# Gated DeltaNet inversion: transposed copies of E by 32x32 block transposes of VectorE

### What does this kernel compute?

```python
m_kk = jnp.where(strict, jnp.einsum('nbhid,nbhjd->nbhij', kb, kc) * decay, 0.0)
a_mat = m_kk + jnp.eye(L, dtype=m_kk.dtype)
rhs = jnp.concatenate([vc * bc[..., None], kb * jnp.exp(gam)[..., None]], axis=-1)
sol = lax.linalg.triangular_solve(a_mat, rhs, left_side=True, lower=True, unit_diagonal=True)
w_v, w_k = sol[..., :DV], sol[..., DV:]
```

### What does the change do?

The base copy is made by `turn_base`, one VectorE transpose over all nine chunks, placed after `sample_state`; the copies after levels 3 and 4 by `turn_blocks`, one VectorE transpose for each third, placed right after the masks of their level. A VectorE transpose turns every 32x32 block in its place. E is made of diagonal blocks of 8, 16 and 32 at these points. The copy after level 5 (blocks of 64) stays on TensorE and ScalarE. The slots of the removed transposes leave the bank order.

```diff
@@ -823,6 +823,7 @@
             NEXT = {AK_: (H_B - 1, 4), AQ_: (H_B, 1), AV_: (H_B, 2)}
             S8, NB8 = 8, P // 8
             LOW = 3
+            BLOCKED = 5
 
             def dense(j):
                 return [("dense", j, g) for g in range(NG)]
@@ -836,20 +837,20 @@
             def order(nxt):
                 slots = thirds("p1") + dense(Q_) + [("rep", 0), ("rep", 1)] + dense(V_)[:2] + normed(Q_) + dense(V_)[2:]
                 if nxt:
-                    slots += dense(K_)[:1] + thirds("e0") + dense(K_)[1:] + dense(Z_)[:1] + thirds("kt", "p2")
+                    slots += dense(K_) + dense(Z_)[:1] + thirds("kt", "p2")
                     slots += dense(Z_)[1:2] + thirds("vt") + dense(Z_)[2:]
                 else:
-                    slots += dense(Z_)[:1] + thirds("e0") + dense(Z_)[1:] + thirds("kt", "p2", "vt")
+                    slots += dense(Z_) + thirds("kt", "p2", "vt")
                 for l in range(LOW, LEVELS):
                     slots += [("z", l, t) for t in range(3)] + [("e", l, t) for t in range(3)]
-                    slots += [("d", l, t) for t in range(3)] if l < LEVELS - 1 else []
+                    slots += [("d", l, t) for t in range(3)] if BLOCKED <= l < LEVELS - 1 else []
                     slots += normed(K_) if nxt and l == LOW else []
                 return slots + thirds("wk") + ([] if nxt else dense(AK_) + dense(AQ_) + dense(AV_))
 
             scan = [(n, c) for c in range(NCH) for n in (("u", "s", "o") if c < NC else ("u", "o", "s0", "s1"))] + \
                    [("turn", t) for t in range(3)]
             early = dense(Q_) + dense(V_) + dense(Z_)[:2] + normed(Q_) + thirds("p1") + dense(Z_)[2:] + dense(K_)[:2]
-            early += [("rep", 0), ("rep", 1)] + dense(K_)[2:] + thirds("e0", "kt", "p2", "vt")
+            early += [("rep", 0), ("rep", 1)] + dense(K_)[2:] + thirds("kt", "p2", "vt")
             early += order(True)[order(True).index(("z", LOW, 0)):]
             FB = Banks(psum[0:3], dense(K_), sem, "b_first")
             KB0 = Banks(psum[6:8], normed(K_), sem, "b_first_norm")
@@ -929,6 +930,7 @@
                 gl = event("b_gl_ready")
                 dx, dt = event("b_exponents", 3), event("b_decays", 3)
                 diag, base, e0 = event("b_at_diagonal", 6), event("b_base", 3), event("b_e0")
+                e0t, et = event("b_e0_turned"), event("b_e_turned", 3 * (BLOCKED - LOW))
                 subst = event("b_substituted", 1 + 2 * (S8 - 1))
                 masked = event("b_masked_ready")
                 um, sgl = event("b_um_ready"), event("b_ss_decayed")
@@ -1227,12 +1229,18 @@
 
                         def level(h, l):
                             for t in range(3):
+                                needs = []
                                 if l == LOW:
                                     wait(pe, diag, h, 2 * t + 2)
-                                of_chunks(h, ("z", l, t), AT, DM, [("e0", t) if l == LOW else ("d", l - 1, t)], n=parts(t))
+                                    wait(pe, e0t, h, 1)
+                                elif l <= BLOCKED:
+                                    wait(pe, et, h, 3 * (l - 1 - LOW) + t + 1)
+                                else:
+                                    needs = [("d", l - 1, t)]
+                                of_chunks(h, ("z", l, t), AT, DM, needs, n=parts(t))
                             for t in range(3):
                                 of_chunks(h, ("e", l, t), Z, E, [("z", l, t)], n=parts(t))
-                            if l < LEVELS - 1:
+                            if BLOCKED <= l < LEVELS - 1:
                                 for t in range(3):
                                     of_chunks(h, ("d", l, t), E, None, [("e", l, t)], transpose=True, n=parts(t))
 
@@ -1251,8 +1259,6 @@
                                 woven(h, K_, 0, h, 3, steps)
                             else:
                                 woven(h, Z_, 0, h, 3, steps)
-                            wait(pe, e0, h, 1)
-                            turned(h, "e0", E)
                             for g in range(1, NG):
                                 whole(h, K_ if nxt else Z_, g, h, 3)
                             if scan:
@@ -1302,8 +1308,6 @@
                                 whole(0, K_, g, 0, 4)
                             replicated(0)
                             whole(0, K_, 2, 0, 4)
-                            wait(pe, e0, 0, 1)
-                            turned(0, "e0", E)
                             turned(0, "kt", KN)
                             wait(pe, kn, 0, 2)
                             products(0, "p2", KN, QN)
@@ -1489,10 +1493,6 @@
                                 out_scale(h - 1)
                             if nxt:
                                 copy_out(h, K_, 1)
-                            if scan:
-                                SB.read(act, h - 1, ("s1", NC))
-                            for t in range(3):
-                                evict(h, ("e0", t), DM)
                             if nxt:
                                 copy_out(h, K_, 2)
                             wait(act, kn, h, 2)
@@ -1570,8 +1570,6 @@
                             silu(0, V_, VS)
                             copy_out(0, K_, 2)
                             first_tap(0, 1, K_)
-                            for t in range(3):
-                                evict(0, ("e0", t), DM)
                             read(act, 0, ("p2", 2))
                             silu(1, K_, KN)
                             read(act, 0, ("vt", 2))
@@ -1725,6 +1723,20 @@
                                 ins = dve.tensor_tensor(E[:, c * L:c * L + L].rearrange("p (b i) -> p b i", i=S8),
                                                         over_chunks(X8[:, c, :], NB8), BO[:].rearrange("p (b i) -> p b i", i=S8), ALU.mult)
                             ins.then_inc(e0.sem, 1)
+
+                        def turn_base(h, scan):
+
+                            if scan:
+                                SB.read(dve, h - 1, ("s1", NC))
+                            wait(dve, e0, h, 1)
+                            dve.transpose(DM[:], E[:]).then_inc(e0t.sem, 1)
+
+                        def turn_blocks(h, l):
+
+                            for t in range(3):
+                                n = parts(t)
+                                taken(dve, h, ("e", l, t))
+                                dve.transpose(third(DM, t)[:, 0:n * L], third(E, t)[:, 0:n * L]).then_inc(et.sem, 1)
 
                         def keys(h, scan):
                             if scan:
@@ -1802,6 +1814,7 @@
                                 new_taps(h + 1)
                             if scan:
                                 sample_state(h - 1)
+                            turn_base(h, scan)
                             last_states(h)
                             unit(h, Q_, QN)
                             if scan:
@@ -1817,11 +1830,13 @@
 
                         def rest(h, nxt, last):
                             level(h, LOW)
+                            turn_blocks(h, LOW)
                             if nxt:
                                 taken(dve, h, ("vt", 2))
                                 exponents(h + 1)
                                 split(h + 1, 2, h, last)
                             level(h, LOW + 1)
+                            turn_blocks(h, LOW + 1)
                             level(h, LOW + 2)
                             level(h, LOW + 3)
                             if nxt:
@@ -1868,6 +1883,7 @@
                         split(1, 1, 0, Z_)
                         substitute(0)
                         expand(0)
+                        turn_base(0, False)
                         for i in range(1, W):
                             conv(1, K_, i)
                         keys(0, False)
```

### What does the profiler show before the change?

The page is one execution under the profiler, slowest core; times in us unless marked ns, Lnnn a source line. Parts: engine busy times, 40 slices in busy tenths (PEclk is TensorE's granted clock), DMA queues, the critical chain, the costliest instruction groups (busy, mean ns, idle before and its releaser), DMA issues.

```text
span 2706.9 us, 40709 instructions
## 1 busy us (share of the span) xinstructions
PE 2596.5 (96%) x16287; PEld 2534.3 (94%) x16287; DVE 1157.1 (43%) x1943; ACT 648.2 (24%) x1352; POOL 621.8 (23%) x317
## 2 busy tenths in 40 slices
PE   7899999999998999995999999999999999999997
PEld 6889999999998899995899999999999999999897
DVE  5856556555652344344411415543133132234434
ACT  5645545455552211111100000010010010010112
POOL 2421212212111111120321323432212212113421
PEclk9999999999999999998999999999999999999998
DMA  4212112212201332553411312111111111111211
GB/s 155 82 46 74 40 58 74 57 34 73 62 20 41 107 52 79 98 73 32 129 40 46 112 41 91 59 47 47 40 46 47 44 43 47 40 47 40 74 37 66
DMA packets 235321, 165.31 MB, mean 61 GB/s; under 512 B 23211, under 2 KB 222443, under 8 KB 235151
## 3 DMA queue, kind: packets, MB, share of 16 engines
q1 hardware_dynamic: 216374, 154.69, 20.3%
q10 hardware_dynamic: 18832, 8.95, 2.3%
HBM read 135.84 MB, written 27.76 MB: 60 GB/s over the span
## 4 chain that ended last, share of the span: by engine, by line
PE 50%; DVE 1%; issue 1%; POOL 0%; ACT 0%; DMA 0%; DVEq 0%; ACTq 0%
PE bank L235 44%; PE bank L247 4%; PE bank L2699 1%; PE bank L2736 0%; DVE hlo L2863 0%; DVE hhi L2860 0%; POOL t_w_lo L222 0%; PE bank L2611 0%; DMA t_w_raw<-in_w_in_dram 0%; DVE hraw L3007 0%; DVE t_x L2929 0%; POOL hlo L2569 0%; DVE hlo L2996 0%; DVE hlo L2994 0%; PE bank L2730 0%
## 5 line engine op out<-in xcount | busy, mean ns | idle before, releaser
L235 PE MATMUL bank<-hhi,c_lo 128*128 128x384 f32 (+1 forms) x1344 | 475.5, 354 | 13.3 <-POOL c_lo L222 7.0
L222 POOL TENSOR_TENSOR t_w_lo<-t_w_raw,t_w_hi 128x1024 fp32r<-128x1024 f32 x112 | 271.1, 2421 | 924.1 <-DVE t_w_hi L217 924.1
L235 PE MATMUL bank<-hhi,c_hi 128*128 128x384 f32 (+1 forms) x1344 | 442.2, 329 | 0.0
L235 PE MATMUL bank<-hlo,c_hi 128*128 128x384 f32 (+1 forms) x1344 | 442.0, 329 | 0.0
L235 PE MATMUL bank<-t_rhi,t_w_lo 128*128 128x384 f32 (+1 forms) x1248 | 408.1, 327 | 2.7 <-issue 2.7
L235 PE MATMUL bank<-t_rhi,t_w_hi 128*128 128x384 f32 (+1 forms) x1248 | 407.8, 327 | 0.0
L235 PE MATMUL bank<-t_rlo,t_w_hi 128*128 128x384 f32 (+1 forms) x1248 | 407.5, 327 | 0.0
L235 PE MATMUL bank<-hhi,t_w_lo 128*128 128x384 f32 (+1 forms) x1224 | 399.8, 327 | 2.2 <-POOL t_w_lo L222 2.2
L235 PE MATMUL bank<-hhi,t_w_hi 128*128 128x384 f32 (+1 forms) x1224 | 400.0, 327 | 0.0
L235 PE MATMUL bank<-hlo,t_w_hi 128*128 128x384 f32 (+1 forms) x1224 | 399.7, 327 | 0.0
L235 PEld LDWEIGHTS bank<-hhi,c_lo 128*128 128x128 f32 x1344 | 254.9, 190 | 18.6 <-POOL c_lo L222 7.5
(11 more groups left out here) (373 smaller groups left out, 3579.9 us busy)
## 6 DMA issues: line engine op xcount, KB each, us to landing
b_w_raw<-in_w_in_dram SPq DMA_DIRECT2D x36, 512.0 KB, 4.0
t_w_raw<-in_w_up_dram SPq DMA_DIRECT2D x32, 512.0 KB, 3.9
t_w_raw<-in_w_down_dram SPq DMA_DIRECT2D x32, 512.0 KB, 3.8
a_w_raw<-in_w_in_dram SPq DMA_DIRECT2D x20, 512.0 KB, 5.3
t_w_raw<-in_w_in_dram SPq DMA_DIRECT2D x16, 512.0 KB, 3.7
b_gam<-ROWS_B SPq DMA_DIRECT2D x8, 576.0 KB, 5.1
b_kb<-ROWS_B SPq DMA_DIRECT2D x8, 576.0 KB, 3.4
b_eg<-ROWS_B SPq DMA_DIRECT2D x8, 576.0 KB, 4.4
```

What stands on the lines that cost most here:

```text
L222: pool.tensor_tensor(self.lo[j % 2][:, 0:kt, :], self.raw[j % self.rs][:, 0:kt, :], self.hi[j % 2][:, 0:kt, :], ALU.subtract).then_inc(sel ...
L235: ins = pe.matmul(out, a[:, k, :], b[:, k, :], start=(start and k == 0 and i == 0), stop=(stop and k == kt - 1 and i == 2))
```

### What were the times without the change?

| | |
|---|---|
| median of three runs | 2710.37 us (2708.34 to 2710.51) |
| span of the profiled execution, first to last instruction | 2706.9 us |
| TensorE busy (matmul) | 2596.5 us, 96% of the span |
| VectorE busy | 1157.1 us, 43% |
| ScalarE busy | 648.2 us, 24% |
| GpSimd busy | 621.8 us, 23% |
| mean granted TensorE clock | 0.983 |
| products with E as the stationary side and the eviction of them, first to last | 161.1 to 845.5 us |

### What was expected?

TensorE was taken to set the pace where the change acts. The first head loses about 1 us, six gain 0.3 to 1, the last about 2.7: 3.5 to 7.7 us gained, so 2705 us, range 2696 to 2713.

### Did it help?

The kernel needs nearly the same time, 0.49% more.

The changed kernel is slower: 2724.72 us (median of four runs, 2721.46 to 2727.82) against 2709.36 us (four runs, the three of the table above and one more, 2708.18 to 2710.51); ratio 1.0049, 95% interval 1.0037 to 1.0061. The profiled execution took 2727.33 us, its span is 2725.6 us, its mean granted clock 0.976 (before 0.983).

What follows compares the result with a forecast made beforehand.

Steps and rivals of the forecast that it cites:

- What the change takes off the critical path: Base transposes and two sets of level transposes leave TensorE: at best about 3 x 0.95 us per head, 23 us; little reaches the end.
- net gain of 0.2 us in the levels of a loop head: Second changed level gains about 0.9 us per head; after the first, masks start 0.7 us late instead of 0.95 us early.
- The removed base transposes: Nine full transposes per head leave TensorE, about 0.95 us at best; in six heads most of it was expected lost.
- The last head: Head without exponents, expected to gain about 2.7 us.
- The price of a VectorE block transpose: Estimated from a 128x1088 product of 1.28 us: 1.3 us for 1152 columns, 0.45 us for a third.
- The feared half rate: Block transpose of fp32 at 2.6 us base, 0.9 us a third: about 1.5 us per head, near 2720 us; slower overall 0.19.
- The chain: Base transpose delays q's normalisation 1.3 us, then queries' scaling, store, keys, TensorE's banks; six heads lose most of 0.95 us.
- The first head: Head expected to lose about 1 us.

### Why was the prediction wrong?

Forecast were 2705 us and a small gain; measured were 2724.72 us and a loss of 0.49%. The main cause of the measured outcome: the base transpose on VectorE (1.37 us) delays the normalisation of q and with it the scaled queries; SyncE waits for those before it issues the store of the previous head's output; the keys (VectorE's scaled copies of what TensorE's K transposes left in PSUM) overwrite the stored buffer and wait for the store to land; and TensorE's next projection waits for the PSUM bank that the keys read. That cost 15.9 us in the six loop heads, and another 6.8 us were lost at half clock behind the waits. Putting the store ahead of SyncE's wait for the queries, with nothing else of the change altered, brought the kernel to 2700.03 us, 0.36% faster than before.

- What the change takes off the critical path was judged nearly right. Foreseen was a net gain of 0.2 us in the levels of a loop head, since the exponents would push the second level's masks 0.7 us back; measured, the masks came 0.60 us later (7.89 instead of 7.29 us after the first level's start), from them to the third level it took 1.13 us less, and the four levels gained 0.50 us. With the level copies alone on VectorE the kernel took 2704.3 us. The removed base transposes brought TensorE 0.7 to 0.9 us per loop head, where 0.95 us was foreseen.
- The last head was to gain 2.7 us and gained 2.4 us, in part by luck: the levels gained 1.8 us as foreseen, the way to the K transposes 2.3 us instead of 0.95 us, and 1.7 us went between the K transposes and the levels, where TensorE waits for the keys.
- The price of a VectorE block transpose was right: 1.3 us was estimated for 1152 columns and 0.45 us for a third; measured were 1.37 us and 0.52 us (1.57 us for three). The feared half rate, by which the kernel was to end near 2720 us, didn't happen; the time came out there by another way.
- The chain was named: base transpose, normalisation of q, scaled queries, store, keys, banks. The step that failed is its size: "in six heads I expect most of the 0.95 us to be lost there", as if the delay could take back no more than the gain. It cost 2.1 to 6.5 us per head, 22.7 us in six. Over the six heads the keys' start slid by 16.7 us against TensorE's K transposes: TensorE came 4.6 us sooner, the store left 6.2 us later (both from the head's first product), and from its issue to the keys it took 5.9 us longer. The kernel before had almost no lead to take that up: in its loop heads TensorE's projection started 0.05 to 0.40 us after the keys had let go of the bank, where the changed kernel needed 0.05 us. The prediction didn't work out that lead; it put nothing down for a slower landing of the store, and the half clock after such a wait was not in the sum at all.
- The first head was to lose about 1 us; it lost 0.3 us up to the end of its levels.

That the base transpose is what costs is shown from both sides: with the base copy alone on VectorE the kernel took 2728.9 us, a ratio of 1.0067. With the base transpose moved behind VectorE's output gate and the rest of the change kept it took 2706.9 us, even with before. Only the 5.8 us by which the profiled spans differ outside heads 1 to 7 stay unexplained; they lie in part ahead of everything that the change touches.

### What carries over to other kernels?

An engine with a busy share of 44% isn't free at every place: before work is put on it, follow what stands behind the new instruction in its order, through the other engines and the DMA queue's own program, to the next thing that TensorE waits for, and work out how much lead that has. A queue that waits in order for one load holds up the store behind it, so issue first what the bottleneck will wait for. When the bottleneck gets faster, the lead of the others over it shrinks by the same amount; that and the delay of the new work have to be added, and set against the lead in the profile.

### What did the runs show of the hardware?

- Short waits of TensorE can cost more than their length: 15.9 us of them took another 6.8 us at half clock. In the changed kernel idle times of 3.94, 2.53, 1.99 and 1.88 us went with 6.8, 3.4, 3.4 and 3.4 us at half clock; those of 2.13 and 1.98 us in two other heads did not. With the base copy alone on VectorE, idle times of 3.91, 2.69 and 2.25 us went with 3.4 us each, and 2.13, 2.05 and 1.74 us with none. After the waits of 0.7 to 1.2 us in the loop heads of the kernels here the clock stayed full.
- The landing of a store hangs on what was issued just ahead of it. In the loop heads the 544 KB store of the output landed 2.7 to 2.8 us after its issue where it went ahead of the 576 KB EG row, 4.8 to 5.1 us after it where it left 0.9 us behind that row, and 5.3 to 5.5 us after it where it left 0.6 us behind with the base transpose after the output gate. In the changed kernel, also 0.6 us behind, it took 5.3 to 7.4 us; the 7.4 us stand in the head with the longest wait, and why it took so long there is not shown.
- The weight cast of VectorE took 1.84 us instead of 0.68 us where it met GpSimd's scaling of the queries: it began at 733.70, the scaling ended at 734.98, and the cast ended 0.56 us later. The Trainium skill, "SBUF — State Buffer", section "SBUF: two separate sides", says that VectorE and GpSimd contend for one shared port pair; its terms call it an exclusive lock whose loser blocks. These rows agree: behind the scaling's end the cast took 0.56 us, near the 0.68 us that it takes alone. It cost nothing here, as VectorE waited 5.62 us for the store behind it.
- The Trainium skill, "VectorE: DVE Perf Modes", section "The three transpose paths", says that VectorE transposes 32x32 blocks only, into SBUF. The rows here don't show the blocks, but the changed kernel rests on them: E has diagonal blocks of up to 32 where it is turned this way. The rows give the price for fp32: 0.578 us for one 128x384, 1.37 us for 128x1152.
